# Unnormed tokens in the first four units of each mixer and in the dense mixer, with the token factor put on when PSUM is evacuated

## What was changed

The first four input units of each layer and all gate and up units of the dense mixer multiply tokens that carry the channel gain but not the norm's factor per token. `high` and `low` make these tokens in two parts into `yb_hi` and `yb_lo`. The sums of squares are taken with a full matrix of ones, so that every partition holds them, one or two units later; root and reciprocal run on a 128 x 256 tile (`rstd_row`). DVE multiplies the results by that factor when it evacuates PSUM (`scaled`). In layer 0's dense mixer the last two gate and up units come ahead of the last two down units. At the start `x` and the first two units land and are split in halves, and PE runs ten float32 matmuls on zeros ahead of the units. The gated norm of the scan is summed on all partitions too. In `PLAN` the steps `dt_row` to `dt_in` come three units later, `conv1` to `xs_T` two, and `xdt` and all after it one.

```diff
-    ("lead", 1), ("dt_row", 1), ("conv0", 1), ("dt_in", 1), ("conv1", 1), ("dt_log", 1), ("conv2", 1), ("dt_out", 1), ("conv3", 1),
-    ("xs_T", 1), ("xdt", 1), ("conv4", 1), ("conv5", 1), ("gelu", 1), ("conv6", 1), ("mean", 1), ("conv7", 1), ("var", 1),
+    ("lead", 2), ("sums", 2), ("dt_row", 1), ("conv0", 1), ("dt_in", 0), ("conv1", 1), ("dt_log", 1), ("conv2", 1), ("dt_out", 1), ("conv3", 1),
+    ("xs_T", 0), ("xdt", 1), ("conv4", 1), ("conv5", 1), ("gelu", 1), ("conv6", 1), ("mean", 1), ("conv7", 1), ("var", 1),
...
-    ("y_sq", 1), ("y_sum", 1), ("y_spread", 0), ("y_norm", 0))
+    ("y_sq", 1), ("y_sum", 1), ("y_norm", 0))
...
+            sp.dma_start(par[:, :PAR_FIRST], par_in[0, :, :PAR_FIRST]).then_inc(par_loaded, 16)
+            for u in range(2):
+                for part in range(2):
+                    if u == 0:
+                        sp.dma_start(x[:, 4 * part:4 * part + 4, :], x_in[:, 4 * part:4 * part + 4, :]).then_inc(x_loaded[part], 16)
+                    some = slice(part * HALF, (part + 1) * HALF)
+                    sp.dma_start(raw[:, u, some], mix_w[0, u, :, some]).then_inc((first_landed, raw_landed)[part][u], 16)
...
+            def high(n, q):
+                gain = P_("norm2" if n % 2 else "norm1")
+                if n:
+                    act.wait_ge(S["x_sum"], PAIRS * (n - 1) + q + 1)
+                for k in (2 * q, 2 * q + 1):
+                    last = A(yb_hi[:, k, :], x[:, k, :], ACT.Copy, scale=gain[:, k:k + 1])
+                last.then_inc(S["xg_hi_done"], 1)
+            def squares(q):
+                A(flat(sq[:, 2 * q:2 * q + 2, :]), flat(x[:, 2 * q:2 * q + 2, :]), ACT.Square).then_inc(S["sq_done"], 1)
+            def norm_std(n):
                 act.wait_ge(S["norm_sum"], n + 1)
-                A(tiles(stat[:, 0:TT], 1), PS[:, 4:4 + TT, 0:1], ACT.Sqrt, bias=C_("eps"), scale=1.0 / D).then_inc(S["std_done"], 1)
+                A(rstd_row[:], bank(7)[:, 0:SEQ], ACT.Sqrt, bias=C_("eps"), scale=1.0 / D).then_inc(S["std_done"], 1)
+            def norm_high(layer):
                 for q in range(PAIRS):
-                    act.wait_ge(S["h_done"], PAIRS * n + q + 1)
+                    act.wait_ge(S["h_done"], PAIRS * layer + q + 1)
                     A(flat(h_hi[:, 2 * q:2 * q + 2, :]), flat(h[:, 2 * q:2 * q + 2, :]), ACT.Copy).then_inc(S["h_hi_done"], 1)
...
+            def half_unit(u, part):
+                some = slice(part * HALF, (part + 1) * HALF)
+                act.wait_ge((first_landed, raw_landed)[part][u], 16)
+                A(hi[:, u, some], raw[:, u, some], ACT.Copy).then_inc((S["first_hi"], hi_done)[part], 1)
...
+                if layer == 0:
+                    act.wait_ge(unit_used, RING)
+                    for part in range(2):
+                        act.wait_ge(x_loaded[part], 16)
+                        high(0, 2 * part)
+                        high(0, 2 * part + 1)
+                        half_unit(0, part)
+                    half_unit(1, 0)
+                    half_unit(1, 1)
+                    for q in range(PAIRS):
+                        squares(q)
+                else:
+                    for q in range(PAIRS):
+                        high(2 * layer, q)
+                        squares(q)
...
+                    def gated_by(i):
+                        act.wait_ge(S["g_scaled"], i + 1)
+                        A(ff_g, ff_g, ACT.Silu).then_inc(S["silu_done"], 1)
                     split(f0, AHEAD)
-                    used(f0)
-                    A(ff_g, bank(4), ACT.Silu).then_inc(S["silu_done"], 1)
+                    norm_std(1)
                     split(f0, 1 + AHEAD)
+                    gated_by(0)
...
+            def low(n, q):
+                gain = P_("norm2" if n % 2 else "norm1")
+                dve.wait_ge(S["xg_hi_done"], PAIRS * n + q + 1)
+                for k in (2 * q, 2 * q + 1):
+                    last = V.scalar_tensor_tensor(yb_lo[:, k, :], x[:, k, :], gain[:, k:k + 1], yb_hi[:, k, :].bitcast(f32), ALU.mult, ALU.subtract)
+                last.then_inc(S["xg_lo_done"], 1)
+            def norm_row(n):
                 dve.wait_ge(S["std_done"], n + 1)
...
+                V.reciprocal(rstd_row[:], rstd_row[:]).then_inc(S["rstd_row"], 1)
+                dve.wait_ge(S["rstd_row"], n + 1)
+            def normed(layer):
...
-                        last = V.scalar_tensor_tensor(h[:, k, :], x[:, k, :], gain[:, k:k + 1], bank(7)[:, 0:SEQ], ALU.mult, ALU.mult)
+                        last = V.scalar_tensor_tensor(h[:, k, :], x[:, k, :], P_("norm1", k, 1), rstd_row[:], ALU.mult, ALU.mult)
                     last.then_inc(S["h_done"], 1)
                     if q:
                         lows(q - 1)
                 lows(PAIRS - 1)
+            def scaled(out_, b):
+                return V.tensor_tensor(tiles(out_), tiles(bank(b)), rstd_pair, ALU.mult)
+            def evacuated(layer, u):
+                dve.wait_ge(unit_used, RING + base_of(layer) + u + 1)
+                scaled(flat(proj[:, 2 * u:2 * u + 2, :]), u).then_inc(S["first_evac"], 1)
...
                 b = base_of(layer)
+                if layer == 0 and u > U_OUT:
+                    dve.wait_ge(unit_used, RING + b + u)
+                    added(u - U_OUT - 1)
                 if last_split(layer, u):
                     split_e(u + AHEAD - MIX_UNITS)
                 else:
                     split(b, u + AHEAD)
-                if U_EARLY <= u < U_GB:
+                if layer == 0 and u > U_OUT:
+                    low(1, u - U_OUT - 1)
+                if u == 2:
+                    norm_row(2 * layer)
+                    normed(layer)
+                    for early in range(FIRST - 1):
+                        evacuated(layer, early)
+                elif u == FIRST - 1:
+                    evacuated(layer, u)
+                elif U_EARLY <= u < U_GB:
...
                     V.tensor_tensor(pairs[:, :, 0, :], pairs[:, :, 0, :], pairs[:, :, 1, :], ALU.add).then_inc(S["yb_sq_added"], 1)
                 elif kind == "y_sum":
                     dve.wait_ge(S["yb_std"], layer + 1)
-                    link(V.reciprocal(stat[:], stat[:]))
-                    n = 2 * GROUPS
-                    V.tensor_tensor(tiles(scr[:], P), C_("ident").rearrange("p (a n) -> p a n", a=1).broadcast_to([P, n, P]),
-                                    tiles(stat[:], 1).broadcast_to([P, n, P]), ALU.mult).then_inc(S["yb_diag"], 1)
+                    link(V.reciprocal(scr[:], scr[:]))
...
                         last = V.scalar_tensor_tensor(y_b[:, c, :], y_b[:, c, :], P_("norm_g", c, 1),
-                                                      bank(4, 2)[:, (c // 2) * SEQ:(c // 2 + 1) * SEQ], ALU.mult, ALU.mult)
+                                                      scr[:, (c // 2) * SEQ:(c // 2 + 1) * SEQ], ALU.mult, ALU.mult)
...
+            def half_unit(u, part):
+                some = slice(part * HALF, (part + 1) * HALF)
+                dve.wait_ge((S["first_hi"], hi_done)[part], u + 1)
+                V.tensor_tensor(lo[:, u, some], raw[:, u, some], hi[:, u, some].bitcast(f32), ALU.subtract)\
+                    .then_inc((S["first_lo"], lo_done)[part], 1)
...
+                    for part in range(2):
+                        low(0, 2 * part)
+                        low(0, 2 * part + 1)
+                        half_unit(0, part)
+                    half_unit(1, 0)
+                    half_unit(1, 1)
...
+                    dve.wait_ge(unit_used, RING + f0)
+                    added(PAIRS - 1)
+                    low(1, PAIRS - 1)
...
+                    def gate_scaled():
+                        scaled(ff_g, 4).then_inc(S["g_scaled"], 1)
+                    def hidden(i, to_hi=hid_hi, to_lo=hid_lo):
+                        scaled(ff_h, 5).then_inc(S["hid_done"], 1)
+                        dve.wait_ge(S["hid_done"], 4 * i + 1)
+                        dve.wait_ge(S["silu_done"], i + 1)
+                        V.tensor_tensor(ff_h, ff_g, ff_h, ALU.mult).then_inc(S["hid_done"], 1)
+                        dve.wait_ge(S["hid_done"], 4 * i + 2)
+                        V.tensor_copy(flat(to_hi), ff_h).then_inc(S["hid_done"], 1)
+                        dve.wait_ge(S["hid_done"], 4 * i + 3)
+                        rest(flat(to_lo), ff_h, flat(to_hi), S["hid_done"])
                     split(f0, AHEAD)
+                    norm_row(1)
+                    dve.wait_ge(unit_used, RING + f0 + 1)
+                    gate_scaled()
                     split(f0, 1 + AHEAD)
-                    dve.wait_ge(S["silu_done"], 1)
                     dve.wait_ge(unit_used, RING + f0 + 2)
                     hidden(0)
...
+                    u = f0 + FF_UNITS - 4
+                    split(u, AHEAD)
+                    dve.wait_ge(unit_used, RING + u + 1)
+                    gate_scaled()
+                    split(u + 1, AHEAD)
+                    dve.wait_ge(unit_used, RING + u + 2)
```

(163 more changed lines are left out.)

95 lines of the change are left out of this document (34 added, 61 removed).

## The program it belongs to

```python
def rmsnorm(x, g):
    xf = x.astype(F32)
    y = xf * lax.rsqrt(jnp.mean(xf * xf, -1, keepdims=True) + EPS)
    return (y * g.astype(F32)).astype(x.dtype)
...
    for layer in range(DEPTH):
        h = rmsnorm(x, norm1_g[layer])
        proj = h @ w_in[layer]
...
        gates = jax.nn.sigmoid((h @ w_gate[layer]).astype(F32)).reshape(bsz, L, N_BRANCH, D)
...
        x = x + merged.astype(x.dtype) @ w_out[layer]
        h2 = rmsnorm(x, norm2_g[layer])
        idx = layer // 2
        if layer % 2 == 0:
            f = swiglu(h2, ffn_wg[idx], ffn_wu[idx], ffn_wd[idx])
        else:
            f = moe_ffn(h2, router_w[idx], moe_wg[idx], moe_wu[idx], moe_wd[idx])
        x = x + f
    return rmsnorm(x, final_g)
```

## Where the time went without the edit

| | |
|---|---|
| median of three runs | 1914.26 us (1913.28 to 1915.39) |
| profiled execution | 1915.28 us, span 1913.5 us |
| PE busy | 1866.2 us (98%) |
| DVE busy | 1449.9 us (76%) |
| ACT busy | 1170.8 us (61%) |
| POOL busy | 342.9 us (18%) |
| mean granted clock of PE | 0.993 of full speed |

### Profiler output for the unedited kernel

How to read it: one execution, slowest core, us unless ns; L and a number is a source line. 1 busy time by engine, 2 the same in 40 slices (tenths; PEclk the granted TensorE clock), 3 DMA queues, 4 the chain that set the end, 5 groups by cost and what they waited for, 6 DMA issues and landing times.

```text
span 1913.5 us, 27821 instructions
## 1 busy us (share of the span) xinstructions
PE 1866.2 (98%) x10559; PEld 1628.5 (85%) x10559; DVE 1449.9 (76%) x1265; ACT 1170.8 (61%) x939; POOL 342.9 (18%) x275
## 2 busy tenths in 40 slices
PE   6999999999999999999999999999999999999997
PEld 6999878899999998878888888888888888888886
DVE  5775667755455675666798888989988898988887
ACT  4555554333335545544767777777777777777775
POOL 1047670000000058740290000000000000000020
PEclk9999999999999999999999999999999999999999
DMA  8444544355452444445599999999999999999994
GB/s 315 177 145 154 187 146 178 139 179 190 179 195 98 175 169 161 169 154 209 190 364 374 379 368 379 381 389 384 368 381 384 380 380 370 382 383 374 383 406 181
DMA packets 74258, 521.29 MB, mean 272 GB/s; under 512 B 8144, under 2 KB 8400, under 8 KB 13136
## 3 DMA queue, kind: packets, MB, share of 16 engines
q1 hardware_dynamic: 71280, 509.34, 70.2%
q0 software_dynamic: 2912, 11.01, 1.6%
HBM read 509.83 MB, written 10.49 MB: 272 GB/s over the span
## 4 chain that ended last, share of the span: by engine, by line
PE 78%; DVE 8%; POOL 6%; ACT 4%; issue 3%; DMA 1%; SPq 0%; ACTq 0%; DVEq 0%; POOLq 0%
PE psum L1317 75%; POOL proj_r L1245 3%; POOL proj_r L1246 3%; ACT weight_hi L395 2%; DVE weight_lo L662 2%; DVE scr L808 2%; PE psum L1757 1%; DMA weight_raw<-moe_w 1%; DVE weight_raw_r L695 1%; DVE scr L803 1%; ACT proj L463 1%; DVE proj_r L695 1%; DMA weight_raw<-mix_w 0%; DVE proj L686 0%; PE psum L1685 0%
## 5 line engine op out<-in xcount | busy, mean ns | idle before, releaser
L662 DVE TENSOR_TENSOR weight_lo<-weight_raw,weight_hi 128x2048 fp32r<-128x2048 f32 x141 | 324.5, 2303 | 236.3 <-ACT weight_hi L395 235.5
L1317 PE MATMUL psum<-h_hi,weight_hi 128*128 128x256 f32 x1248 | 359.1, 288 | 9.1 <-DVE h_lo L665 6.5
L395 ACT ACTIVATE weight_hi<-weight_raw 128x2048 fp32r<-128x2048 f32 x141 | 268.7, 1908 | 142.9 <-PE psum L1317 140.8
L1317 PE MATMUL psum<-h_lo,weight_hi 128*128 128x256 f32 x1248 | 355.6, 285 | 0.0
L1317 PE MATMUL psum<-h_hi,weight_lo 128*128 128x256 f32 x1248 | 355.4, 285 | 0.0
L1317 PE MATMUL psum<-weight_lo,y_hi 128*128 128x512 f32 x768 | 305.2, 397 | 2.5 <-DVE weight_raw_r L695 2.5
L1317 PE MATMUL psum<-weight_hi,y_hi 128*128 128x512 f32 x768 | 301.6, 393 | 2.4 <-DVE y_lo L665 1.8
L1317 PE MATMUL psum<-weight_hi,y_lo 128*128 128x512 f32 x768 | 299.2, 390 | 0.0
L1317 PE MATMUL psum<-weight_lo,y_lo 128*128 128x512 f32 x672 | 263.3, 392 | 0.0
L1317 PEld LDWEIGHTS psum<-h_hi,weight_hi 128*128 128x128 f32 x1248 | 242.0, 194 | 12.1 <-issue 6.9
L1317 PEld LDWEIGHTS psum<-h_lo,weight_hi 128*128 128x128 f32 x1248 | 242.2, 194 | 0.2
(11 more groups left out here) (306 smaller groups left out, 3211.3 us busy)
## 6 DMA issues: line engine op xcount, KB each, us to landing
proj<-moe_w SPq DMA_DIRECT2D x144, 1024.0 KB, 6.6
weight_raw<-moe_w SPq DMA_DIRECT2D x144, 1024.0 KB, 6.5
weight_raw<-mix_w SPq DMA_DIRECT2D x108, 1024.0 KB, 4.8
first_raw<-moe_w SPq DMA_DIRECT2D x48, 1024.0 KB, 6.7
weight_raw<-ff_w SPq DMA_DIRECT2D x33, 1024.0 KB, 4.7
made_rows<-zeros POOLq DMA_DIRECT2D x1, 4096.0 KB, 17.0
made_rows<-pool_tmp SPq DMA_DIRECT2D x8, 512.0 KB, 5.0
par<-par_in SPq DMA_DIRECT2D x2, 768.0 KB, 9.6
```

What stands on the lines that cost most here:

```text
L395: A(hi[:, slot, :], raw[:, slot, :], ACT.Copy).then_inc(hi_done, 1)
L662: V.tensor_tensor(lo[:, slot, :], raw[:, slot, :], hi[:, slot, :].bitcast(f32), ALU.subtract).then_inc(lo_done, 1)
L1317: return nc.tensor.matmul(o, a, b_, start=start, stop=stop, skip_group_check=True, **k)
```

## Timing with the edit

Run time stayed within half a per cent, down by 0.4%.

The changed kernel takes 1906.06 us (median of five runs, 1904.94 to 1906.61) against 1914.26 us (median of five, 1912.5 to 1915.39): a ratio of 0.996, with a 95% interval of 0.9948 to 0.9972. It is faster by 8.2 us; 24 us were forecast, and the range ended at 1897 us. The profiled execution has a span of 1904.2 us, PE busy for 1863.3 us and DVE for 1484.6 us.

A forecast was written before the change was run, and what follows sets the result against it. TensorE was taken to set the end nearly everywhere, idle only where a norm must finish before the next stage. Gains 7.5 + 6.5 + 12 - 2 = 24 us gave 1890 us, range 1884 to 1897.

The forecast's parts named there:

- the forecast's 2 us for the norm: Gated norm of the scan, both layers: 2 us subtracted from the gain, 1 us per layer for waits under the later plan.
- 1 us per layer for waits there: Gated norm of the scan: plan one unit longer leaves one unit less before its consumer, costing 1 us per layer.
- the way to the other side: Slow 1024-wide reciprocal on VectorE stalls TensorE some 15 us per layer, clock drops: about 1920 us; slower given 0.03.
- The start: Layer 0's first input unit: near 11.5 us instead of 19.30, at the faster rate, about 2 us of sums; net gain 7.5 us.
- Into the dense part: Last mixer matmul to the dense part's unbroken run: 8.5 us lost become 2 us of sums, gain 6.5 us.
- Into layer 1: Dense part's end to layer 1's first units: 2 us hidden-tile wait, 11 and 1 (halting) go, 2 of sums come; gain 12 us.
- the 14 us that the forecast counted as lost: Before layer 1's units: 2 us waiting for the last hidden tile, 11 us until units start, 1 us halting.
- The hidden VectorE work: Extra VectorE work, four evacuations of 0.7 us and two scalings per dense step, hides behind units of 5.8 us.

## Review

### Why the prediction was wrong

The prediction was 1890 us, within 1884 to 1897; measured were 1906.06 us. It had the direction right and the places of the gain. It mis-sized the cost of the gated norm of the scan, and by less the gain into layer 1. Of the 15.8 us that are missing (24 - 8.2) the norm takes 12.6 and layer 1 takes 5.0; the dense part gave 1.8 more than forecast. With the forecast's 2 us for the norm and the measured gains elsewhere, the time would have been about 1893.5 us.

**The main cause.** The change also sums the gated norm on all partitions, so that its reciprocal runs on VectorE over 128 x 1024 values instead of 128 x 8. It takes 6.55 us against 0.20 us; a multiply of the same width takes 1.23 us. The plan had been made one unit longer, which left one unit of TensorE's work, where there were two, between the step that normalizes and its consumer. TensorE waits 5.0 us there in each layer, and its granted clock is then 0.50 for some 6 us (318.2 to 324 us in layer 0, 871 to 877 us in layer 1), so that three units take 19.4 instead of 16.5 us. With the later plan's other waits that takes back 7.25 us in layer 0 and 7.3 us in layer 1, 14.6 us in all. With the gated norm alone put back to columns (sums by a column of ones, a reciprocal of 8 columns, a diagonal matrix, matmuls that spread it) the later plan took back 1.6 us in a layer and the kernel took 1895.3 us; with a reciprocal of 1024 columns added to that kernel, its result unread, 1905.8 us (five runs from 1899.5 to 1907.6); with the wide norm kept but it and the steps ahead of it, from the pooling output on, one unit earlier, 1894.2 us. So the outcome needs both, the wide reciprocal and the late place. In the old plan, without the rest of the change, the wide norm took the kernel from 1913.6 to 1915.4 us.

**The step that failed.** The prediction allowed "1 us per layer for waits there"; it measured 7.3 us, and 1.6 us once the norm was in columns again. It did name a slow wide reciprocal with stalls of 15 us in each layer, but as the way to the other side, and left it out of the likeliest case. The trace of the kernel before had no reciprocal of 1024 columns, but it had a price. These are two of its groups of instructions on VectorE (busy us, mean ns of one, idle before):

```profile
L785 DVE RECIPROCAL small<-small 128x32 f32<-128x32 f32 x2 | 0.7, 352 | 0.1
L903 DVE RECIPROCAL stat<-stat 128x8 f32<-128x8 f32 x2 | 0.4, 203 | 0.7 <-ACT stat L494 0.7
```

24 columns more cost 149 ns, 6.2 ns a column, so an estimate for 1024 columns is 6.4 us; 6.55 us were measured. The Trainium skill, "VectorE: DVE Perf Modes", section "First, the fixed hardware budget", says that a reciprocal runs as an iterative divide with a repeat count of 8, unlike an add. The traces agree in kind: 6.55 us against 1.23 us is a ratio of 5.3.

**The start: right, in part by luck.** Forecast were the first unit near 11.5 us at the faster rate and a gain of 7.5 us. Measured: 12.24 us, from the second matmul at 0.28 us, and a lead of 7.52 us by the first gate unit. The trace bears out that the ten dummy matmuls hold it. This is the last input that its first matmuls needed, on VectorE:

```profile
9.14 1.23 DVE L1002 TENSOR_TENSOR weight_lo<-weight_raw,weight_hi 128x1024 fp32r<-128x1024 f32 x1 [0.20 <-ACT weight_hi L546]
```

It was ready at 10.37 us (9.14 + 1.23), and TensorE went from the last dummy to the first unit without a break; no run left the dummies out. The four float32 matmuls for the sums delayed the next unit by 1.5 us, for which 2 us were forecast. The lead six units on is about 6.5 us, an estimate from the two timelines (the step `dt_in` at 41.01 us before and at 51.77 us after, with three units of 5.77 us more ahead of it). The last 1 us came in the steps of the branches, where TensorE waited 3.3 us in two places before and 2.5 us in one after; the forecast had not counted that.

**Into the dense part: right, somewhat small.** Forecast 6.5 us, measured 8.3 us. The first dense unit follows the last mixer unit without a break, at 367.66 us.

**Into layer 1: the wait gone as forecast, what follows it not.** Forecast 12 us, measured 7.0 us. The wait for the last hidden tile is gone. But the forecast let the unnormed tokens follow at once, and they do not. This is the timeline of TensorE there, after the change:

```profile
560.86 0.36 PE L1424 MATMUL psum<-yb_hi,weight_hi 128*128 128x256 f32 x1 [1.24 <-DVE yb_lo L735]
...
562.16 0.39 PE L1424 MATMUL psum<-yb_hi,weight_hi 128*128 128x256 f32 x1 [0.36 <-DVE yb_lo L735]
...
565.00 0.38 PE L1424 MATMUL psum<-yb_hi,weight_hi 128*128 128x256 f32 x1 [1.87 <-DVE yb_lo L735]
...
566.57 0.42 PE L1424 MATMUL psum<-yb_hi,weight_hi 128*128 128x256 f32 x1
566.78 0.41 PE L1424 MATMUL psum<-yb_lo,weight_hi 128*128 128x256 f32 x1
```

Adding a pair to `x`, its high part on ScalarE and its low part on VectorE go back and forth pair by pair, and TensorE waits 1.24 + 0.36 + 1.87 = 3.5 us for them. From 566.57 us on matmuls start 0.21 us apart instead of 0.12 us, until 569.8 us. In estimates from the two timelines: before, the two units from 562.26 to 588.94 us took 15.1 us more than 2 x 5.77 us, near the 14 us that the forecast counted as lost. After, the four units from 559.46 to 589.88 us took 7.3 us more than 4 x 5.77 us: 1.5 us for the sums and some 5.8 us for the waits and the slower matmuls, where the forecast left 2 us for the sums alone. That leaves 7.8 us, and 0.8 us were lost again up to the first gate unit; where, was not tried.

**The hidden VectorE work: right where it was meant.** In the dense mixer, where two scalings were added in each step, the run of 1712 matmuls has no break, 206.20 us or 0.120 us for each. In layer 0's input units, where the four evacuations were added, TensorE has no wait between 20 and 60 us.

### What to carry to other kernels

Spreading a sum over all partitions saves a matmul and a diagonal, but it multiplies the width of what follows: look at the duration of each follower, of the reciprocal above all, at the new width, and count the units between it and its consumer. Where the old trace has no instruction of that width, two narrower ones give an estimate of its price per column. An instruction that is off the path in one plan is on it when the plan moves by one unit. And when the same engines split the weights and do the norms, a long instruction delays the weights queued behind it, even where its own result comes in time.

### What the runs showed of the hardware

A reciprocal on VectorE took 6.55 us for 1024 columns and 1.75 us for 256, 6.4 to 6.8 ns a column (0.35 us for 32 and 0.20 us for 8), against 1.2 ns a column for a multiply of 1024 columns (1.23 us), all in float32 on 128 partitions. It was the same 6.55 us in all four traces that had it, with a tile or with a broadcast of ones as its input.

The price of a wait of TensorE was not its length. After 5.0 us the granted clock was 0.50 in both layers. After 3.07 us, with a reciprocal of 1024 columns added to the norm in columns, it was 1.00 in both layers of the profiled execution. With the wide norm one unit earlier, the same wait of 2.2 us was followed in layer 0 by 72 matmuls in 18.18 us, and in layer 1 by 72 in 16.64 us. What decides it stays open here. The Trainium skill, "TensorE: Matmul & The Clock Gate", Part 1, states that the clock gate has two settings only, half and full rate. The traces agree: the granted clock of the changed kernel is 0.50 from 566.6 to 569.7 us and 1.00 from 570 to 576 us, with matmuls 0.21 and 0.12 us apart.
